# Attention units cut into two halves by head

**Trace summary.** The page is one execution under the profiler, slowest core; times in us unless marked ns, Lnnn a source line. Parts: engine busy times, 40 slices in busy tenths (PEclk is TensorE's granted clock), DMA queues, the critical chain, the costliest instruction groups (busy, mean ns, idle before and its releaser), DMA issues.

```text
span 2008.1 us, 28724 instructions
## 1 busy us (share of the span) xinstructions
PE 1885.5 (94%) x10493; PEld 1608.1 (80%) x10493; DVE 1374.5 (68%) x2563; ACT 717.0 (36%) x963; POOL 783.0 (39%) x543
## 2 busy tenths in 40 slices
PE   6999876687999999999999999989999999999997
PEld 4999544476988888888888888878888888888886
DVE  4244558465297889679588957467777777777774
ACT  3013207542043453454345335523323223223232
POOL 2000300011055675675677567545333333233322
PEclk8999988888999999999999999999999999999999
DMA  8325734541235796798699689999999899999981
GB/s 327 95 99 29 274 102 165 183 180 53 63 134 172 244 386 238 264 383 326 213 352 378 235 283 348 336 359 378 359 326 326 308 335 313 325 329 318 321 302 53
DMA packets 222866, 512.78 MB, mean 255 GB/s; under 512 B 34793, under 2 KB 131305, under 8 KB 217649
## 3 DMA queue, kind: packets, MB, share of 16 engines
q1 hardware_dynamic: 174096, 312.22, 46.3%
q0 software_dynamic: 46080, 167.79, 22.7%
q10 hardware_dynamic: 2592, 31.51, 3.9%
HBM read 438.78 MB, written 72.38 MB: 255 GB/s over the span
## 4 chain that ended last, share of the span: by engine, by line
PE 59%; DMA 4%; POOL 3%; DVE 2%; SPq 1%; ACT 1%; issue 1%; DVEq 0%; ACTq 0%; POOLq 0%
PE experts_ps L1923 31%; PE experts_ps L1905 25%; DMA u_raw<-in_uT 3%; POOL u_low L183 2%; PE experts_ps L1916 2%; DMA s_ar<-scratch_HG 1%; PE experts_ps L1893 1%; POOL gather_rows L1752 1%; ACT token_gates L2083 1%; SPq L1819 1%; ACT u_high L2011 1%; DVE s_vr L2267 0%; DVE whot L2271 0%; SPq L1871 0%; DMA s_vr<-in_v_tab 0%
## 5 line engine op out<-in xcount | busy, mean ns | idle before, releaser
L1905 PE MATMUL experts_ps<-h2h,u_high 128*128 128x480 f32 x1024 | 395.8, 387 | 7.6 <-POOL u_low L183 7.6
L1923 PE MATMUL experts_ps<-s_ah,s_vh 128*128 128x480 f32 x1024 | 388.6, 379 | 7.9 <-DVE s_al L2288 7.9
L183 POOL TENSOR_TENSOR u_low<-u_raw,u_high 128x1024 fp32r<-128x1024 f32 x128 | 309.5, 2418 | 220.0 <-ACT u_high L2011 176.1
L1905 PE MATMUL experts_ps<-h2h,u_low 128*128 128x480 f32 x1024 | 388.2, 379 | 0.0
L1905 PE MATMUL experts_ps<-h2l,u_high 128*128 128x480 f32 x1024 | 388.1, 379 | 0.0
L1923 PE MATMUL experts_ps<-s_al,s_vh 128*128 128x480 f32 x1024 | 387.7, 379 | 0.0
L1923 PE MATMUL experts_ps<-s_ah,s_vl 128*128 128x480 f32 x1024 | 387.7, 379 | 0.0
L1740 POOL DMA_INDIRECT gather_rows<-in_v_tab,expert_index x128 | 187.2, 1462 | 332.4 <-DVE u_raw L2300 230.9
L2035 ACT CAST s_vh<-s_vr 128x1024 fp32r<-128x1024 f32 x128 | 134.5, 1051 | 425.4 <-PE experts_ps L1923 402.1
L2286 DVE TENSOR_TENSOR s_vl<-s_vr,s_vh 128x1024 fp32r<-128x1024 f32 x128 | 156.7, 1224 | 146.0 <-ACT s_vh L2035 145.9
L1905 PEld LDWEIGHTS experts_ps<-h2h,u_high 128*128 128x128 f32 x1024 | 193.0, 188 | 39.7 <-POOL u_low L183 11.2
(11 more groups left out here) (414 smaller groups left out, 2847.5 us busy)
## 6 DMA issues: line engine op xcount, KB each, us to landing
u_raw<-in_uT SPq DMA_DIRECT2D x128, 512.0 KB, 4.4
s_vr<-in_v_tab SPq DMA_DIRECT2D x128, 512.0 KB, 6.8
scratch_HG<-s_ar SPq DMA_DIRECT2D x128, 240.0 KB, 5.2
scratch_G<-token_gates ACTq DMA_DIRECT2D x15, 2048.0 KB, 11.2
s_ar<-scratch_HG SPq DMA_DIRECT2D x128, 240.0 KB, 5.5
token_gates<-scratch_G SPq DMA_DIRECT2D x30, 960.0 KB, 10.4
mod_first<-in_w_ada SPq DMA_DIRECT2D x4, 2048.0 KB, 9.5
wa_second<-in_w_ada SPq DMA_DIRECT2D x4, 2048.0 KB, 7.9
```

The costliest lines, as they stand in the source:

```text
L183: eng.tensor_tensor(self.low[:, s, :, :], self.raw[:, s, :, :], self.high[:, s, :, :].bitcast(F32), ALU.subtract).then_inc(self.low_done, 1)
L1905: mm = pe.matmul(hP[:, slot, 0:NDENSE], w[:, slot, k, :], x[:, k, 0:NDENSE], start=(k == 0 and w is u.high and x is m.h2h), stop=(k == KD ...
L1923: mm = pe.matmul(yP[:, c, 0:NDENSE], v[:, s, c * P:(c + 1) * P], a[:, s, 0:NDENSE], start=(start and a is ah and v is vh), stop=(stop and ...
```

**Starting point.**

- median of 3 runs: 2012.98 us (2006.36 to 2013.19)
- the profiled execution: 2009.95 us, span 2008.1 us
- share of the span: TensorE: 94%
- VectorE, ScalarE, GpSimd: 68%, 36%, 39%
- last VectorE work of the scan block ends: 291.6 us
- first score product starts: 295.6 us
- first scan of the attention block starts: 310.0 us
- last subtraction of the attention block ends: 375.2 us
- last VectorE work of the attention block ends: 391.5 us
- VectorE busy, 310 to 370 us: 9.97, 9.94, 9.45, 8.46, 6.50, 9.97 us of each 10
- TensorE busy, 310 to 370 us: 4.12, 8.44, 7.67, 8.11, 7.02, 4.57 us of each 10

**Computes.**

```python
def stick_breaking(q, k, v, q_pos, k_pos):
    z = jnp.einsum('bqhd,bkhd->bhqk', q, k).astype(jnp.float32) * (HEAD_DIM ** -0.5)
    valid = k_pos[None, :] < q_pos[:, None]
    log_keep = jnp.where(valid, jax.nn.log_sigmoid(-z), 0.0)
    after = lax.cumsum(log_keep, axis=3, reverse=True) - log_keep
    w = jnp.where(valid, jnp.exp(jax.nn.log_sigmoid(z) + after), 0.0)
    return jnp.einsum('bhqk,bkhd->bqhd', w.astype(v.dtype), v)
```

**Modification.** The 2,560 score columns of a prompt unit are laid out by head: head 0 in columns 0 to 1279, head 1 in 1280 to 2559. The products (0, 1) and (1, 1) share the bank of columns 1024 to 1535, so the product (1, 1) is made with the first half. `take`, `softplus`, `sums` and the last Exp (`weights`) are each done in two instructions, one for each half; in the sample units only the take stays whole. TensorE makes the scores of a unit in two parts, head 0 first, with the transposes of the unit two before it between and after them. VectorE now takes a half of unit u+1 after the sums of the same half of unit u.

```diff
@@ -65,7 +65,7 @@
 
 
 CAP = 40.0
-ATT_AT = {(0, 3): 0, (1, 3): 512, (0, 2): 1024, (0, 0): 1408, (1, 2): 1536, (1, 0): 1920, (0, 1): 2048, (1, 1): 2304}
+ATT_AT = {(0, 3): 0, (0, 2): 512, (0, 0): 896, (0, 1): 1024, (1, 1): 1280, (1, 3): 1536, (1, 2): 2048, (1, 0): 2432}
 ATT_W, ATT_S = 2560, 4 * (PAST + LSEQ)
 
 
@@ -981,11 +981,13 @@
     vnew_in, o_out = sem("past_vnew_in"), sem("att_o_out")
     m.sampled_back = sem("sampled_back")
     zeroed, q_ready = sem("att_zeroed"), sem("past_q_ready")
-    z_made, z_taken, grown, soft, summed = sem("att_grown"), sem("att_z_made"), sem("att_z_taken"), sem("att_soft"), sem("att_summed")
+    z_made, z_taken, grown, soft, summed = sem("att_z_made"), sem("att_z_taken"), sem("att_grown"), sem("att_soft"), sem("att_summed")
     shared_bank, arg_done, w_done = sem("att_shared_bank"), sem("att_arg"), sem("att_w")
     t_made, t_taken, o_made, o_taken = sem("att_t_made"), sem("att_t_taken"), sem("att_o_made"), sem("att_o_taken")
     r_made, r_taken, half_done = sem("att_r_made"), sem("att_r_taken"), sem("att_half_done")
 
+    part = lambda u, h: slice(h * WP // 2, (h + 1) * WP // 2) if u < NP else slice(h * WS // 2, (h + 1) * WS // 2)
+    parts_to = lambda u, h=1: 2 * u + h + 1
     turn_of = lambda u: u * NG + max(0, min(u - 1, NP))
     row_turn = lambda u: turn_of(u + 1) + NG
     batch = lambda u: range((u - NP) * NB, (u - NP + 1) * NB)
@@ -1010,10 +1012,10 @@
             for b in range(NV):
                 load_v(b)
             load_new(NP)
-            sp.wait_ge(z_made, NP + 1)
+            sp.wait_ge(z_made, 2 * NP + 1)
             for b in range(NB, NSEQ):
                 load_k(b)
-            sp.wait_ge(z_made, NP + 2)
+            sp.wait_ge(z_made, 2 * NP + 2)
             for b in range(NV, NV + NB):
                 load_v(b)
             sp.wait_ge(o_made, NP + 1)
@@ -1041,38 +1043,39 @@
 
         @block.tensor
         def _(pe):
-            def scores(u):
-                if u:
-                    pe.wait_ge(z_taken, u if u <= NP else NP + 2)
-                if u < NP:
-                    for g, t in ((0, 1), (0, 3), (1, 3), (0, 2), (1, 2), (0, 0), (1, 0), (1, 1)):
-                        at, r, n = segments[g, t], slice(64 * g, 64 * g + 64), (t + 1) * P
-                        if (g, t) == (1, 1):
-                            pe.wait_ge(shared_bank, u + 1)
-                        mm = pe.matmul(zP[:, at:at + n], m.qkT[r, u, t * P:(t + 1) * P], m.qkT[r, 4 + u, 0:n],
-                                       start=True, stop=True)
-                        if (g, t) == (0, 1):
-                            mm.then_inc(shared_bank, 1)
-                    mm.then_inc(z_made, 1)
-                else:
-                    pe.wait_ge(q_ready, 2)
-                    for b in batch(u):
-                        s = b % NB
-                        pe.wait_ge(k_in[s], 16 * (u - NP + 1))
-                        q = lambda k: qB[:, k, b, :, :].rearrange("p g q -> p (g q)")
-                        for k in range(4):
-                            pe.matmul(zP[32 * k:32 * k + 32, s * PAST:(s + 1) * PAST], q(k), kc[:, s, k, :],
-                                      start=True, stop=True)
-                        for k in range(4):
-                            at = NB * PAST + s * LSEQ
-                            mm = pe.matmul(zP[32 * k:32 * k + 32, at:at + LSEQ], q(k),
-                                           m.qkT[:, 4 + k, SEQ + b * LSEQ:SEQ + (b + 1) * LSEQ], start=True, stop=True)
-                    mm.then_inc(z_made, 1)
-
-            def turn(u):
+            def scores(u, h):
+                for g, t in (((0, 3), (0, 2), (0, 0), (0, 1), (1, 1)), ((1, 3), (1, 2), (1, 0)))[h]:
+                    if u and (g, t) in ((0, 3), (0, 1)):
+                        pe.wait_ge(z_taken, parts_to(u - 1, 0 if t == 3 else 1))
+                    if (g, t) == (1, 1):
+                        pe.wait_ge(shared_bank, u + 1)
+                    at, r, n = segments[g, t], slice(64 * g, 64 * g + 64), (t + 1) * P
+                    mm = pe.matmul(zP[:, at:at + n], m.qkT[r, u, t * P:(t + 1) * P], m.qkT[r, 4 + u, 0:n],
+                                   start=True, stop=True)
+                    if (g, t) == (0, 1):
+                        mm.then_inc(shared_bank, 1)
+                mm.then_inc(z_made, 1)
+
+            def past_scores(u):
+                pe.wait_ge(z_taken, parts_to(u - 1))
+                pe.wait_ge(q_ready, 2)
+                for b in batch(u):
+                    s = b % NB
+                    pe.wait_ge(k_in[s], 16 * (u - NP + 1))
+                    q = lambda k: qB[:, k, b, :, :].rearrange("p g q -> p (g q)")
+                    for k in range(4):
+                        pe.matmul(zP[32 * k:32 * k + 32, s * PAST:(s + 1) * PAST], q(k), kc[:, s, k, :],
+                                  start=True, stop=True)
+                    for k in range(4):
+                        at = NB * PAST + s * LSEQ
+                        mm = pe.matmul(zP[32 * k:32 * k + 32, at:at + LSEQ], q(k),
+                                       m.qkT[:, 4 + k, SEQ + b * LSEQ:SEQ + (b + 1) * LSEQ], start=True, stop=True)
+                mm.then_inc(z_made, 1)
+
+            def turn(u, h):
                 w = z[u % 3]
-                pe.wait_ge(w_done, u + 1)
-                for n in range(NG):
+                pe.wait_ge(w_done, parts_to(u, h))
+                for n in ((0, 1), (2, 3, 4))[h]:
                     c = turn_of(u) + n
                     if c >= 2:
                         pe.wait_ge(t_taken, c - 1)
@@ -1127,12 +1130,16 @@
                                            vnew[0:LSEQ, s, k * P:(k + 1) * P], start=False, stop=True)
                         mm.then_inc(o_made, 1)
 
-            scores(0)
-            scores(1)
+            for u in range(2):
+                for h in range(2):
+                    scores(u, h)
             for u in range(NU):
-                if u + 2 < NU:
-                    scores(u + 2)
-                turn(u)
+                if u + 2 >= NP and u + 2 < NU:
+                    past_scores(u + 2)
+                for h in range(2):
+                    if u + 2 < NP:
+                        scores(u + 2, h)
+                    turn(u, h)
                 if 0 < u <= NP:
                     turn_rows(u - 1)
                 outputs(u)
@@ -1141,23 +1148,30 @@
         def _(act):
             width = lambda u: WP if u < NP else WS
 
-            def softplus(u):
-                act.wait_ge(z_taken, u + 1 if u < NP else NP + 2 * (u - NP + 1))
+            def softplus(u, h):
+                act.wait_ge(z_taken, parts_to(u, h) if u < NP else parts_to(u))
                 if u >= 2:
-                    act.wait_ge(arg_done, u - 1)
-                t = a[u % 2][:, 0:width(u)]
-                act.activation(t, z[u % 3][:, 0:width(u)], ACT.Exp).then_inc(grown, 1)
-                act.wait_ge(grown, u + 1)
+                    act.wait_ge(arg_done, parts_to(u - 2, h))
+                t = a[u % 2][:, part(u, h)]
+                act.activation(t, z[u % 3][:, part(u, h)], ACT.Exp).then_inc(grown, 1)
+                act.wait_ge(grown, parts_to(u, h))
                 act.activation(t, t, ACT.Ln, bias=1.0).then_inc(soft, 1)
 
+            def weights(u, h):
+                act.wait_ge(arg_done, parts_to(u, h))
+                w = z[u % 3][:, part(u, h)]
+                act.activation(w, w, ACT.Exp).then_inc(w_done, 1)
+
             act.preload_act_table_set("natural_log_exp_and_others")
-            softplus(0)
-            softplus(1)
+            for u in range(2):
+                for h in range(2):
+                    softplus(u, h)
             for u in range(NU):
-                act.wait_ge(arg_done, u + 1)
-                act.activation(z[u % 3][:, 0:width(u)], z[u % 3][:, 0:width(u)], ACT.Exp).then_inc(w_done, 1)
+                weights(u, 0)
                 for n in range(NG):
                     c = turn_of(u) + n
+                    if n == 2:
+                        weights(u, 1)
                     act.wait_ge(t_made, c + 1)
                     if n == 0 and u:
                         act.wait_ge(o_made, u if u <= NP else NP + NB)
@@ -1171,7 +1185,8 @@
                     act.copy(m.oN[:, 0:4, (u - 1) * P:u * P], tP[:, c % 2, :].rearrange("p (t d) -> p t d", t=4)
                              ).then_inc(t_taken, 1)
                 if u + 2 < NU:
-                    softplus(u + 2)
+                    for h in range(2):
+                        softplus(u + 2, h)
 
         @block.vector
         def _(dve):
@@ -1184,13 +1199,15 @@
             dve.tensor_scalar(hide16[:, :], hide16[:, :], CAP, None, ALU.add).then_inc(half_done, 1)
             dve.tensor_reduce(half[:, :], by_head[:, :].rearrange("p (k g) -> p g k", g=2), AX, ALU.add).then_inc(half_done, 1)
 
-            def take(u):
-                dve.wait_ge(z_made, u + 1)
+            def take(u, h):
                 if u >= 3:
```

(31 more changed lines are left out.)

**Predicted.** The prediction took VectorE to set the pace in the attention block, with little to win there. It summed 2013 - 1 (start) + 3 (output waits) = 2015 us, range 2006 to 2023.

**After the run.** The kernel now needs 0.74% more time.

The changed kernel takes 2024.17 us (median of 5 runs, 2022.49 to 2024.86) against 2010.28 us for the kernel before (5 runs, 2006.36 to 2013.19): a ratio of 1.0074, 95% interval 1.0057 to 1.0091, so 11 to 18 us slower. The profiled execution took 2024.17 us, its span is 2022.3 us, 14.2 us more than before.

The account below looks back on a forecast made before the run.

Parts of the forecast that it names:

- VectorE sets the pace and little can be won: Attention block, first scan to last subtraction: VectorE hardly idle; only 5.6 us of gaps and a few us at either end winnable.
- Halving leaves the sum of VectorE's work alone: VectorE in the attention block: score copy, scan, subtraction and output copy still sum to about 11.8 us a unit when halved.
- The heads overlap today and won't when one follows the other: TensorE's score products: losing the heads' overlap costs about 1.6 us more per unit for four units, twice that at low clock.
- VectorE loses 1 to 3 us per unit at the output wait: VectorE, attention block: waits for output products after gaining 1 us at the start, some 3 to 4 us behind at the end.
- The way to clearly slower: Attention block: output wait costs 3 us in each of six units, cache loads slip too; 2026 us, slower given 10%.
- the likeliest case: Whole kernel: 2015 us, no change to speak of; within 0.5% given 86%.

**Why the prediction was wrong.**

It forecast 2015 us in a range of 2006 to 2023, no change to speak of; the kernel took 2024.17 us and is 0.74% slower. The forecast was 2 us above the 2013 us from which it started, three runs' median; against the 2010.28 us of five runs the kernel lost 13.9.

The main cause: the change made TensorE deliver the output products of the attention block too late for VectorE, in two ways that hide each other. The scores are made head after head and lose their overlap in TensorE, and the second half's last Exp waits in ScalarE's queue behind two copies, so that the transposes stop for 1.9 us in their middle. With both put back and all else still in halves, the block took 95.4 us against 106.8 in the changed kernel and 95.9 before, and the kernel 2012.76 us, within 0 to 0.3% of the kernel before. With one alone put back the block gained only 2.7 us (heads alternating) or 3.3 us (Exp first), and both together 11.4: as long as one of the two is left, VectorE still waits for the output products, 8.5 us and 8.1 us in all, against 9.9 in the changed kernel and 0.9 with both repaired.

Point by point:

- **VectorE sets the pace and little can be won; about 1 us at the start.** Right for the kernel before and for the start; behind the first scan the changed kernel's VectorE stood idle 11.5 us instead of 5.6. The first scan came 3.7 us earlier, but one score copy that used to lie ahead of it (2.8 us) now lies behind it, which leaves 0.9 us. Even with both costs repaired the halves win next to nothing: the block of 95.4 us is about 0.5 below that of before, and the kernel is not faster.
- **Halving leaves the sum of VectorE's work alone.** Nearly: 11.3 us for a unit's copy, scan and subtraction in halves against 11.0 whole. Over the six units this comes to something under 2 us, and it was left out of the sum.
- **The heads overlap today and won't when one follows the other; 1.6 us more per unit, twice that at the low clock.** The effect is there, the size too small. With the order alone changed in the kernel before, a unit's products took 9.29 us instead of 4.60 at the low clock of 0.50 (4.7 more, not 3.2) and 4.90 instead of 2.44 at 1.00 (2.5 more, not 1.6). The prediction took the overlap from an estimate of 4.0 us for full-height products one after another, against 2.44 measured; that a score product is two instructions is shown by the sixteen records for a unit's eight products (x16 in the earlier trace rows), and the rows of the two heads are the kernel's own slices of qkT, 64 rows each (64*128 in the same lines). The estimate was low by 0.9 us. That the heads overlap while they alternate is read from the factor of 2.0 between the two orders, the same at both clocks; no trace shows more of it than these times.
- **VectorE loses 1 to 3 us per unit at the output wait, 3 to 4 us in all.** This is the term that failed, by its size: the waits came to 9.94 us. The first alone was 6.15 us: 3.78 us of scores stood between the transposes, and the output products took 4.40 us instead of 2.38, with the clock still at 0.50 (330 to 334 us). The second unit's copy did not wait, the next two waited 1.85 and 1.94. Against that, 3.95 us of VectorE's waits for scores went away. The sum doesn't follow from its own price either: 1 to 3 us per unit is 4 to 12 us for the four prompt units alone, where it put 3.
- **The late Exp was not in the sum at all.** The prediction named TensorE's order and VectorE's, but not that ScalarE's second Exp stands behind copies that need transposes. In the kernel before, splitting the last Exp this way, with nothing else halved, made the block 4.4 us longer. Such a hole can cost more than its 1.9 us: behind the one in the changed kernel's unit 2 the clock was back at 0.50 (356 to 358 us), and that unit's output products took 3.09 us instead of 2.38. Behind the one in unit 3, also 1.90 us, it stayed at 1.00 (366 to 374 us) and they took 2.38.
- **Nothing was put down for the end of the block.** From the last subtraction to the last output copy it is 20.3 us instead of 16.3; with the Exp ahead of the copies it is 16.9. There VectorE has no more work that could hide TensorE's holes.
- **The way to clearly slower** named the output wait with 3 us in each of six units. The waits were fewer and uneven; the time it gave, 2026 us, was nearer than the likeliest case, and that by luck: six waits of 3 us would by its own sum have made 2030.

By stretches: 3.7 us won ahead of the first scan; 10.6 lost from there to the last subtraction (6.0 of gaps, the moved copy of 2.8, the rest the halves' own cost); 4.0 lost at the end; 10.9 in sum. The measured difference of 11 to 18 us may hold some more outside the block, where the one trace of each kernel shows 3.4 us in the experts, no more than those differ between other kernels that leave them alone.

How much of the 10.9 us is the low clock's own is not separated by any run, and the two costs above both go with a lower clock. Head after head it stayed at 0.50 from the first score product until about 335 us in the changed kernel and about 343 with the order alone changed, where it stood at 1.00 at 300 to 302 us before; and it was at 0.50 at 356 to 358 us, behind the hole in the changed kernel's unit 2.

**What to carry to other kernels.**

Splitting an operation in two pays only if every queue that serves the halves is followed, not just the engine that is split: write down for each engine in order which instruction the second half stands behind, and whether that one needs the engine that waits for it. When products of less than the full height are put in another order, look at which rows neighbouring products use: here sixteen instructions of 64 rows took 4.60 and 2.44 us with the two heads alternating, 9.29 and 4.90 head after head. Price the new order by what such products take one after another (the estimate from full-height ones gave 4.0 us, 4.90 was measured), not by the old group's time. And if one repair brings back much less than its share, repair the other suspect as well before dropping either, since costs on one queue can hide each other, as here: 2.7 and 3.3 us back alone, 11.4 together.

**What was not expected of the hardware.**

TensorE was busy 9.94 and 9.68 of 10 us with score products of 64 rows, head after head, in the kernel after, and the granted clock stayed at 0.50 through both stretches and until about 335 us. The order of the products made this difference already in the kernel before. With its own, alternating order the clock stood at 1.00 right behind the first unit's 4.60 us of products:

```profile
298.00:300.00 2.00, 2.00 (x11) 1.43 (x7) 0.00 (x0) 0.00 (x0) 0.00 (x0) 0.50 1.03 418
300.00:302.00 2.00, 0.19 (x2) 0.00 (x0) 1.76 (x1) 0.00 (x0) 0.00 (x0) 1.00 1.01 426
```

With only the order changed to head after head it was still at 0.50 behind the first unit's 9.29 us of products (298.62 to 307.91), and rose only at about 343 us:

```profile
306.00:308.00 2.00, 1.91 (x5) 1.00 (x3) 0.05 (x1) 0.00 (x0) 0.00 (x0) 0.50 1.01 426
308.00:310.00 2.00, 0.00 (x0) 0.00 (x0) 2.00 (x1) 0.00 (x0) 0.00 (x0) 0.50 1.01 426
```

So with TensorE busy nearly all the time in both orders (2.00 of 2 us ahead of the rise, 1.91 of 2 in the order without one), the clock rose in the one and not in the other. Every one of these kernels enters the block at 0.50, behind 7.9 to 8.4 us without products. What sets the clock is not shown by these traces.

The stretch behind a hole in the transposes was slow too. In the three kernels with a hole of 1.84 to 1.90 us in unit 0's transposes (the late Exp alone in the kernel before; the changed kernel with alternating heads; the changed kernel with the scores moved ahead) the clock was at 0.50 behind it (324 to 330 us in each) and unit 0's output products took 4.53 us. With the second Exp ahead of the copies they took 2.37, with alternating heads and without, at 1.00 (324.51 to 326.88 and 328.30 to 330.67 us). But they took 4.40 us in the changed kernel, where scores fill the hole, and 4.37 in the kernel with whole units and scores head after head, which has none, both at 0.50: the low clock stood there without a hole too.
